# Hybrid RG-LRU and attention layer: Y units with both parts of h side by side, three orders moved

## The chip, the core and the metric

One NeuronCore of a Trainium2 chip runs the kernel. The metric is the device time of one execution in microseconds (us), the median of the runs. TensorE (PE) multiplies into eight banks of PSUM, VectorE (DVE), ScalarE (ACT) and GpSimd (POOL) work beside it, and SyncE (SP) issues the transfers. The engines run apart from each other and meet at semaphores.

## The reference

One layer on 256 tokens of width 1024, all in float32:

```
h = rms_norm(x);  xr, yg, q, k, v = split(h @ w_in)              # five parts of 512
xr = causal_conv4(xr);  r, i = sigmoid(xr @ w_a + b_a), sigmoid(xr @ w_i + b_i)
log_a = -8 * r * softplus(-lambda)
u = sqrt(-expm1(2 * log_a)) * (i * xr);   y_lru = scan(exp(log_a), u) * gelu(yg)
y_attn = causal attention of 8 heads of 64, with a slope per head
x = x + concat(rms_norm(y_lru), rms_norm(y_attn)) @ w_out
gate, val = split(causal_conv3(rms_norm(x) @ w_up));  x = x + (gelu(gate) * val) @ w_down
```

## The kernel before

All weights come as 94 "units" of 128 x 1024 numbers, in one stream and in the order of use: Q (units 0 to 3), K (4 to 7), X (8 to 11), Y (12 to 15), V (16 to 19), W_out (20 to 27), and then the feed-forward units. To keep float32 precision a product is made of three in a faster format: each operand is split in a high part and a low part, and the kernel adds high x high, low x high and high x low. The high part of a weight unit is a copy (ScalarE, line 381, or VectorE, line 691, for the units listed in VECTOR_HI), the low part is always VectorE's subtraction (line 703). Both lie in rings of six tiles, w_hi and w_lo. The activations h have their parts side by side in one tile, h_both, with h_hi and h_lo as its two halves.

Each engine has its order written out by hand, and everything within an engine runs in that order. What meets at the change:

- TensorE: `y_unit(c)` calls `cols_unit`, which for each of eight chunks issues the three products (`three`, lines 1062, 1063 and 1066) of 256 columns into one half of a bank; units 0 and 1 share bank 2, and 2 and 3 bank 3. Then V's units (`rows_unit`), the transposes of the last four heads' probabilities (`transpose_p`, line 1213) between V's units 1 and 2, the attention products (`attend`, line 1306), and W_out. The y half of W_out is units 20 to 23, twelve matmuls each; the attention half is units 24 to 27, where two pieces are made unit after unit (six matmuls each) and the other three afterwards. Before a unit, `split(u)` waits for its low part.
- ScalarE: the gates, decays, exponentials, the root (line 526), then gelu of Y straight from the two banks (line 530), copies of the transposed probabilities (line 475) and of V (line 543), and the high part of y for W_out (line 535).
- VectorE: low parts of the weights in the order of the units, with other work between: the shift of the scores (line 800), a chain of small operations for lambda (lines 840 to 850), the scaling of the last four heads (`row_scale`, lines 812 and 815), the lru product, scan and y product (lines 874, 876 and 880), sums, low parts of y and of the attention's output (lines 885 and 906), the four additions of the y half to x (`y_add`, line 919), and then the low parts of units 27 and 28 and the additions of the attention half (line 933).
- SyncE reloads a raw tile when VectorE has made the low parts of the units that lay in it.

Of the kernel before, what the change touches and what calls it, by code (L numbers as in the profile page):

```python
# [27 lines left out]
ALU = mybir.AluOpType  # L28
AX_X = mybir.AxisListType.X

P = 128
HALF = P // 2
D_MODEL = 1024
SEQ = 256
# [12 lines left out]
KC = D_MODEL // P  # L47
TT = SEQ // P
LC = LRU_WIDTH // P
# [3 lines left out]
RING = 6  # L53
# [7 lines left out]


U_Q, U_K, U_X, U_Y, U_V, U_O = 0, 4, 8, 12, 16, 20
VECTOR_HI = (1, 0, 2, 17, 18, 20, 21, 19, 22, 31)
VECTOR_AHEAD = (20, 21, 22, 31)
U_FFN = 28
U_SPARE = U_FFN + 2
# [41 lines left out]
def build_layer(nc, x, stream, params, gates, out):  # L109
    with ExitStack() as ctx:  # L110
# [3 lines left out]
        def sem(name):  # L114
            return ctx.enter_context(nc.semaphore(name))


        bank = [ctx.enter_context(nc.psum_tensor(f"bank{b}", [P, 512], F32)) for b in range(8)]
        raw = [sb(f"raw{r}", [P, 2 * UNIT]) for r in range(RAW)]
        w_hi = [sb(f"w_hi{r}", [P, UNIT], F32R) for r in range(RING)]  # L120
        w_lo = [sb(f"w_lo{r}", [P, UNIT], F32R) for r in range(RING)]
        x_tok = sb("x_tok", [P, TT, D_MODEL])
        h_both = sb("h_both", [P, KC, 2, SEQ], F32R)
        h_hi, h_lo = h_both[:, :, 0, :], h_both[:, :, 1, :]
        mix_hi = sb("mix_hi", [P, KC, SEQ], F32R)
        mix_lo = sb("mix_lo", [P, KC, SEQ], F32R)
# [5 lines left out]
        ygate = sb("ygate", [P, LC, SEQ])  # L132
# [61 lines left out]
        hi_done, lo_done, unit_used = sem("hi_done"), sem("lo_done"), sem("unit_used")  # L194
# [5 lines left out]
        own_hi, q_scale_done, f_added = sem("own_hi"), sem("q_scale_done"), sem("f_added")  # L200
# [4 lines left out]
        lam_exp, log_c_done = sem("lam_exp"), sem("log_c_done")  # L205
        decay_done, a2_done, one_m_a2, root_done = sem("decay_done"), sem("a2_done"), sem("one_m_a2"), sem("root_done")
        lru_in, scan_done = sem("lru_in"), sem("scan_done")
        ygate_done, y_done, y_sq_done, y_chunks = sem("ygate_done"), sem("y_done"), sem("y_sq_done"), sem("y_chunks")
        y_hi, wy_done = sem("y_hi"), sem("wy_done")
        mix_ready = sem("mix_ready")  # L210
# [31 lines left out]
        def by_chunk(tile):  # L242

            return tile[:, :].rearrange("p (kc n) -> p kc n", kc=KC)

        def up_bank(s, which):
# [2 lines left out]


        Q_ACC, K_ACC, X_ACC = bank[0:2], bank[2:4], bank[4:8]
        Y_ACC, V_ACC = bank[2:4], bank[4:6]
        QK_T = bank[0:4]
        S_BANK, P_BANK = (*bank[0:4], *bank[0:2], *bank[4:6]), (*bank[6:8], *bank[0:2])
        OUT_T, A_ACC = bank[5], (bank[4], bank[2])
# [2 lines left out]
        Y_PIECES = ((0, slice(0, 512), bank[0][:, 0:512]), (0, slice(512, 1024), bank[1][:, 0:512]),  # L258
                    (1, slice(0, 512), bank[6][:, 0:512]), (1, slice(512, 1024), bank[7][:, 0:512]))
# [10 lines left out]
        def hi_count(u):  # L270

            return u + 1 - sum(v <= u for v in VECTOR_HI)

# [24 lines left out]
        def slope(h):  # L298
            return 2.0 ** (-8.0 * (h + 1) / HEADS)
# [75 lines left out]
        def _(act):  # L375
# [131 lines left out]
            for n, c in enumerate(GATE_ORDER):  # L507
                act.wait_ge(gates_done, 2 * (n // 2) + 2)
                act.activation(gate_r[:, c, :], gate_acc(0, c), ACT.Sigmoid, bias=par[:, B_A + c:B_A + c + 1])
                for rows, swapped in ((slice(0, HALF), slice(HALF, P)), (slice(HALF, P), slice(0, HALF))):  # L510
                    ins = act.activation(gate_i[rows, c, :], gate_acc(1, c)[swapped, :], ACT.Sigmoid,
                                         bias=par[rows, B_I + c:B_I + c + 1])
# [13 lines left out]
            act.activation(flat(tanh_a), flat(tanh_a), ACT.Sqrt, scale=-1.0).then_inc(root_done, 1)  # L526

            for j in range(2):
                act.wait_ge(unit_used, U_Y + 2 * j + 2)
                act.activation(ygate[:, 2 * j:2 * j + 2, :], Y_ACC[j][:, :].rearrange("p (c t) -> p c t", c=2),  # L530
                               ACT.Gelu_apprx_tanh).then_inc(ygate_done, 1)
            for h in range(4, HEADS):
                p_out(h)
# [143 lines left out]
        def _(dve):  # L677
# [8 lines left out]
            def hi(u):  # L686

                dve.wait_ge(raw_landed[(u // 2) % RAW], 16 * (u // 2 // RAW + 1))
                if u >= RING:
                    dve.wait_ge(unit_used, u - RING + 1)  # L690
                dve.tensor_copy(w_hi[u % RING][:, :], raw_unit(u)).then_inc(own_hi, 1)  # L691

            def lo(u, it=None):

                if u in VECTOR_HI:
                    if u >= RING and u not in VECTOR_AHEAD:
                        hi(u)
                    dve.wait_ge(own_hi, VECTOR_HI.index(u) + 1)
                else:
# [6 lines left out]
            def los(*units):  # L706
                for u in units:
                    lo(u)
# [59 lines left out]
            def head_sums(g):  # L768
                dve.wait_ge(qk_sq, g + 1)
                dve.tensor_reduce(qk_ss[:, g, :], sq_tok.rearrange("p (h d) -> p h d", h=HEADS), AX_X,  # L770
                                  ALU.add).then_inc(qk_sum, 1)
# [22 lines left out]
            def shift(h):  # L794
                dve.wait_ge(scores, h + 1)
                if h == 0:
                    dve.wait_ge(dist_done, 1)
                for m in range(TT):
                    part = slice(KEY_AT[m], KEY_AT[m] + KEYS[m])
                    ins = dve.tensor_tensor_reduce(probs[h][:, part], S_BANK[h][:, part],  # L800
                                                   neg_dist[:, 2 * P - KEYS[m]:2 * P], -slope(h), 3.4e38, ALU.add,
                                                   ALU.min, neg_max[:, h, m:m + 1])
                ins.then_inc(shifted, 1)

            def row_reciprocals(h):
                dve.wait_ge(probs_done, TT * (h + 2))
                dve.reciprocal(row_rec[:, h:h + 2, :], row_sum[:, h:h + 2, :]).then_inc(row_rec_done, 1)

            def row_scale(h):
# [3 lines left out]
                for m in range(TT):  # L813
                    part = probs[h][:, KEY_AT[m]:KEY_AT[m] + KEYS[m]]
                    dve.tensor_scalar(part, part, row_rec[:, h, m:m + 1], None, ALU.mult).then_inc(vector_scaled, 1)

            head_sums(0)
            head_sums(1)
            head_norms(0, Q_ACC)
# [13 lines left out]
            row_reciprocals(0)  # L833
            conv_rest(3)
            row_reciprocals(2)
            los(15, 16)


# [9 lines left out]
            link(dve.tensor_scalar(lam_p, par[:, LAMBDA:LAMBDA + LC], -1.0, 0.0, ALU.mult, ALU.max))  # L848
            link(dve.scalar_tensor_tensor(lam_p, lam_s, 2.0, lam_p, ALU.mult, ALU.add))
            dve.tensor_scalar(log_c, lam_p, -LRU_C, None, ALU.mult).then_inc(log_c_done, 1)  # L850
            shift(4)
            shift(5)
            shift(6)
# [3 lines left out]
            dve.tensor_tensor(flat(gate_i), flat(gate_i), flat(xc), ALU.mult).then_inc(lru_in, 1)  # L857
            los(17, 18)
            hi(20)

            dve.wait_ge(a2_done, 1)
            dve.scalar_tensor_tensor(flat(tanh_a), flat(gate_r), 1.0, flat(tanh_a), ALU.add,
# [3 lines left out]
            hi(21)  # L866
            row_scale(6)
            row_scale(7)
            los(19)
            hi(22)  # L870

            dve.wait_ge(root_done, 1)
# [186 lines left out]
        def _(pe):  # L1059
# [8 lines left out]
            def split(u, it=None):  # L1068

                pe.wait_ge(lo_done, at_pass(it, LOOP_UNITS, lo_count(u)))  # L1070

            def cols_unit(u, acc, it=None, h_ready=None):

                split(u, it)
                whi, wlo = by_chunk(w_hi[u % RING]), by_chunk(w_lo[u % RING])
                for kc in range(KC):
                    if h_ready is not None:
                        pe.wait_ge(h_ready, KC + kc + 1)
                    ins = three(acc, whi[:, kc, :], wlo[:, kc, :], h_hi[:, kc, :], h_lo[:, kc, :],
                                kc == 0, kc == KC - 1)  # L1080
                ins.then_inc(unit_used, 1)
# [18 lines left out]
            def rows_unit(u, first_unit, banks):  # L1100

                split(u)
                for kc in (2 * (u - first_unit), 2 * (u - first_unit) + 1):
                    for m in range(TT):
                        ins = rows_product(u, kc, m, banks)
                ins.then_inc(unit_used, 1)
# [117 lines left out]
                ins.then_inc(gates_done, 1)  # L1224

            def y_unit(c):
                cols_unit(U_Y + c, Y_ACC[c // 2][:, SEQ * (c % 2):SEQ * (c % 2 + 1)])

            pe.wait_ge(hi_done, hi_count(U_K))
            for kc in range(2):  # L1230
                for m in range(TT):
                    cols, tok = slice(512 * kc, 512 * (kc + 1)), slice(P * m, P * (m + 1))
                    pe.matmul(K_ACC[m][:, :], h_hi[:, kc, tok], w_hi[U_K][:, cols], start=kc == 0, stop=False)
            split(U_K)
            for kc in range(2):
                for m in range(TT):
                    cols, tok = slice(512 * kc, 512 * (kc + 1)), slice(P * m, P * (m + 1))
                    pe.matmul(K_ACC[m][:, :], h_hi[:, kc, tok], w_lo[U_K][:, cols], start=False, stop=False)
                    ins = pe.matmul(K_ACC[m][:, :], h_lo[:, kc, tok], w_hi[U_K][:, cols], start=False, stop=False)
# [24 lines left out]
            pe.wait_ge(shifted, HEADS)  # L1264
            rows_unit(U_V, U_V, V_ACC)
            rows_unit(U_V + 1, U_V, V_ACC)
            for h in range(4, HEADS):
                transpose_p(h)
            rows_unit(U_V + 2, U_V, V_ACC)
            split(U_V + 3)  # L1270
            for m in range(TT):
                for k in range(2):
                    kc, cols, tok = KC - 2 + k, slice(512 * k, 512 * (k + 1)), slice(P * m, P * (m + 1))
                    at = (U_V + 3) % RING
                    ins = three(V_ACC[m][:, :], h_hi[:, kc, tok], h_lo[:, kc, tok],
                                w_hi[at][:, cols], w_lo[at][:, cols], False, k == 1)
# [37 lines left out]
            for h in range(HEADS):  # L1314
                ins = attend(h, 1)
# [2 lines left out]


            pe.wait_ge(shifted, HEADS)  # L1320
            for j in range(LC):
                if j == LC - 1:
                    out_sums()
                u = U_O + j
                split(u)
                for i in range(len(Y_PIECES)):
                    ins = y_piece(u, i)
                    if j == LC - 1 and i < len(Y_PIECES) - 1:
                        ins.then_inc(wy_done, 1)
                ins.then_inc(unit_used, 1)  # L1330
# [11 lines left out]
            for j in range(LC, KC):  # L1342
                split(U_O + j)
                for i in range(2):
                    ins = a_piece(U_O + j, i)
                    if j == KC - 1:
                        ins.then_inc(wout_done, 1)
            for i in range(2, len(A_PIECES)):
                if i == 3:
                    pe.wait_ge(out_summed, 2 * TT)  # L1350
                for j in range(LC, KC):
                    if i == 4 and j == LC:
                        transpose_f(0)
                    ins = a_piece(U_O + j, i)
# [175 lines left out]
```

## Time and profile before

| | |
|---|---|
| median of 3 runs | 290.03 us (289.96 to 290.14) |
| profiled execution | 290.13 us, of it 288.4 us span |
| TensorE busy | 284.1 us (99%), granted clock 1.00 of full speed |
| VectorE busy | 244.2 us (85%) |
| ScalarE busy | 202.9 us (70%) |
| HBM traffic | 52.23 MB, 181 GB/s over the span |

The span is what the profiler saw from the first to the last instruction; the 1.7 us around it belong to the execution too. Busy counts the time in which an engine had an instruction at work. Matmuls overlap, so their starts, not their durations, tell how fast they follow each other.

### The profile page before, as it was taken

The numbers are of one execution on the slowest core, as the hardware profiler recorded it, in microseconds if no ns is written. First come the engines' busy times: TensorE is split into PE (matmuls) and PEld (weight loads), VectorE is DVE, ScalarE is ACT, GpSimd is POOL, SyncE is SP. The second block draws the span as 40 slices with busy tenths as digits, with TensorE's granted clock in tenths as the row PEclk, the third lists the DMA queues.
The fourth block names the chain that finished last, engine by engine and source line by source line (L and its number), as shares of the span: only waits on it lengthen the run. The fifth ranks groups of instructions, "written<-read, shape, count | busy, mean of one in ns | idle before, by whom it ended". The sixth has DMA issues, their size and how long they took to land.

```text
span 288.4 us, 5012 instructions
## 1 busy us (share of the span) xinstructions
PE 284.1 (99%) x1642; PEld 246.6 (86%) x1642; DVE 244.2 (85%) x448; ACT 202.9 (70%) x389; POOL 11.4 (4%) x26
## 2 busy tenths in 40 slices
PE   8999999999999999999999999999999999999996
PEld 7688999898788999888888888888888888888885
DVE  2998898889999888999988788888888888888765
ACT  4893599999897687778676766667666666676540
POOL 3000004600000000000000000000000000000000
PEclk9999999999999999999999999999999999999999
DMA  7999950440365705375647474544647454100003
GB/s 276 428 419 419 398 186 7 148 145 14 134 228 209 257 38 164 130 291 166 278 145 287 148 261 177 160 162 152 252 145 291 145 181 178 77 0 0 0 0 145
DMA packets 8111, 52.23 MB, mean 181 GB/s; under 512 B 928, under 2 KB 1312, under 8 KB 2080
## 3 DMA queue, kind: packets, MB, share of 16 engines
q1 hardware_dynamic: 7920, 51.50, 48.1%
q0 software_dynamic: 176, 0.53, 0.5%
q8 instruction: 9, 0.15, 0.2%
q14 instruction: 6, 0.05, 0.0%
HBM read 50.98 MB, written 1.05 MB: 180 GB/s over the span
## 4 chain that ended last, share of the span: by engine, by line
PE 95%; DMA 2%; DVE 1%; ACT 1%; SPq 0%; issue 0%
PE bank L1419 25%; PE bank L1062 15%; PE bank L1063 14%; PE bank L1066 14%; PE bank L1423 13%; PE bank L1118 3%; PE bank L1372 3%; DMA x_tok<-in_x_dram 2%; PE bank L1383 1%; PE bank L1182 1%; PE bank L1306 1%; PE bank L1213 1%; PE bank L1222 1%; PE bank L1339 1%; PE bank L1176 1%; DVE w_hi L691 0%
## 5 line engine op out<-in xcount | busy, mean ns | idle before, releaser
L703 DVE TENSOR_TENSOR w_lo<-raw,w_hi 128x1024 fp32r<-128x1024 f32 x93 | 110.9, 1221 | 4.5 <-ACT w_hi L381 3.9
L381 ACT ACTIVATE w_hi<-raw 128x1024 fp32r<-128x1024 f32 x83 | 84.2, 1058 | 2.3 <-PE bank L1066 1.9
L1419 PE MATMUL bank<-h_both,w_hi 128*128 128x512 f32 x320 | 79.6, 391 | 0.0
L1419 PEld LDWEIGHTS bank<-h_both,w_hi 128*128 128x128 f32 x320 | 58.8, 188 | 11.3
L1423 PEld LDWEIGHTS bank<-h_both,w_lo 128*128 128x128 f32 x320 | 43.7, 191 | 3.1
L1423 PE MATMUL bank<-h_both,w_lo 128*128 128x256 f32 x320 | 44.7, 283 | 0.0
L614 ACT ACTIVATE tanh_a<-bank 128x256 f32<-128x256 f32 x44 | 16.7, 381 | 38.7 <-PE bank L1423 38.7
L1063 PE MATMUL bank<-w_lo,act_hi 128*128 128x512 f32 (+1 forms) x90 | 34.9, 388 | 0.0
L1062 PE MATMUL bank<-w_hi,act_hi 128*128 128x512 f32 (+1 forms) x90 | 34.9, 388 | 0.0
L1066 PE MATMUL bank<-w_hi,act_lo 128*128 128x512 f32 (+1 forms) x90 | 34.6, 385 | 0.0
L622 ACT ACTIVATE xc<-ygate,par 128x256 f32<-128x256 f32 x44 | 26.2, 596 | 4.2 <-DVE ygate L985 4.2
L985 DVE TENSOR_TENSOR ygate<-bank,tanh_a 128x256 f32<-128x256 f32 x44 | 18.6, 422 | 12.1 <-ACT tanh_a L614 12.0
L996 DVE SCALAR_TENSOR_TENSOR xc<-ygate,par,xc 128x254 f32<-128x254 f32 x44 | 21.3, 483 | 5.1 <-DVE xc L992 0.2
L992 DVE SCALAR_TENSOR_TENSOR xc<-ygate,par,xc 128x255 f32<-128x255 f32 x44 | 21.2, 481 | 3.2 <-ACT xc L622 3.2
L1066 PEld LDWEIGHTS bank<-w_hi,act_lo 128*128 128x128 f32 x90 | 16.9, 188 | 3.5
L1062 PEld LDWEIGHTS bank<-w_hi,act_hi 128*128 128x128 f32 x90 | 17.0, 189 | 2.9
L1063 PEld LDWEIGHTS bank<-w_lo,act_hi 128*128 128x128 f32 x90 | 17.0, 189 | 2.6
L1062 PE MATMUL bank<-h_both,w_hi 128*128 128x256 f32 x64 | 18.6, 291 | 0.0
L1063 PE MATMUL bank<-h_both,w_hi 128*128 128x256 f32 x64 | 18.1, 283 | 0.0
L1066 PE MATMUL bank<-h_both,w_lo 128*128 128x256 f32 x64 | 18.1, 283 | 0.0
L628 ACT ACTIVATE gate_r<-xc 128x256 f32<-128x256 f32 x22 | 9.2, 418 | 11.1 <-DVE xc L996 11.1
L1062 PE MATMUL bank<-w_hi,mix_hi 128*128 128x512 f32 (+1 forms) x36 | 13.5, 374 | 0.0
(193 smaller groups left out, 411.4 us busy)
## 6 DMA issues: line engine op xcount, KB each, us to landing
raw<-in_stream_dram SPq DMA_DIRECT2D x47, 1024.0 KB, 4.8
x_tok<-in_x_dram SPq DMA_DIRECT2D x2, 512.0 KB, 5.0
out_dram<-x_tok SPq DMA_DIRECT2D x3, 256.0 KB, 2.1
p_T<-in_gates_dram POOLq DMA_DIRECT2D x1, 512.0 KB, 9.5
out_dram<-x_tok SPq DMA_DIRECT2D x2, 128.0 KB, 2.0
par<-in_params_dram SPq DMA_DIRECT2D x1, 117.0 KB, 6.6
mix_g<-in_params_dram POOLq DMA_DIRECT2D x1, 4.0 KB, 5.6
```

The source lines that it names most:

```text
L381: act.activation(hi_tile(u)[:, :], raw_unit(u), ACT.Copy).then_inc(hi_done, 1)
L614: act.activation(cross[which][s % 2], up_bank(s, which)[:, SEQ:2 * SEQ], ACT.Copy).then_inc(cross_out, 1)
L622: act.activation((conv_g, conv_v)[which][s % 2], joined[which][s % 2], ACT.Identity, bias=par[:, bass.ds(col + FFN_B, 1)], scale=par[:, ba ...
L703: dve.tensor_tensor(w_lo[u % RING][:, :], raw_unit(u), hi_tile(u)[:, :].bitcast(F32), ALU.subtract).then_inc(lo_done, 1)
L985: dve.tensor_tensor(joined[which][s % 2], up_bank(s, which)[:, 0:SEQ], cross[which][s % 2], ALU.add).then_inc((joined_g, joined_v)[which], 1)
L992: dve.scalar_tensor_tensor(acc[:, 1:SEQ], joined[which][s % 2][:, 0:SEQ - 1], par[:, bass.ds(col + (FFN_W + 2 * STEPS), 1)], acc[:, 1:SEQ] ...
L996: dve.scalar_tensor_tensor(acc[:, 2:SEQ], joined[which][s % 2][:, 0:SEQ - 2], par[:, bass.ds(col + FFN_W, 1)], acc[:, 2:SEQ], ALU.mult, AL ...
L1062: pe.matmul(acc, lhs_hi, rhs_hi, start=first, stop=False, skip_group_check=resumed)
L1063: pe.matmul(acc, lhs_hi, rhs_lo, start=False, stop=False, skip_group_check=resumed)
L1066: return pe.matmul(acc, lhs_lo, rhs_hi, start=False, stop=last, skip_group_check=resumed)
L1419: pe.matmul(acc[:, :], whi[:, kc, :], h_both[:, kc, :, :].rearrange("p b t -> p (b t)"), start=kc == 0, stop=False)
L1423: ins = pe.matmul(acc[:, 0:SEQ], wlo[:, kc, :], h_hi[:, kc, :], start=False, stop=kc == KC - 1)
```

## The change

`y_unit` gets its own form: for each chunk one matmul with the high weights over all 512 columns of h_both (high and low part of h side by side, a whole bank), and then, for each chunk, one with the low weights over the high half. The bank then holds two parts, and VectorE adds them into `ygate` (`y_join`, a reduction over pairs). Unit c uses bank 2 + c % 2, so units 2 and 3 wait for the joins 0 and 1. ScalarE's gelu reads and writes `ygate`. VectorE makes join 0 ahead of the low parts of units 15 and 16, join 1 behind the lambda chain, and joins 2 and 3 behind the last scaling. The low part of unit 19 goes from behind that scaling to ahead of the wait for `a2_done`, and VECTOR_HI follows. The last transposes of the probabilities are issued behind V's third unit. The first unit of W_out is issued by kind: four matmuls high x high, four with the low weights, four with the low y.

```
-VECTOR_HI = (1, 0, 2, 17, 18, 20, 21, 19, 22, 31)
+VECTOR_HI = (1, 0, 2, 17, 18, 20, 19, 21, 22, 31)
-        Y_ACC, V_ACC = bank[2:4], bank[4:6]
+        Y_SIDES, V_ACC = bank[2:4], bank[4:6]
             for j in range(2):
-                act.wait_ge(unit_used, U_Y + 2 * j + 2)
-                act.activation(ygate[:, 2 * j:2 * j + 2, :], Y_ACC[j][:, :].rearrange("p (c t) -> p c t", c=2),
+                act.wait_ge(y_joined, 2 * j + 2)
+                act.activation(ygate[:, 2 * j:2 * j + 2, :], ygate[:, 2 * j:2 * j + 2, :],
                                ACT.Gelu_apprx_tanh).then_inc(ygate_done, 1)
+            def y_join(c):
+                dve.wait_ge(unit_used, U_Y + c + 1)
+                dve.tensor_reduce(ygate[:, c, :], Y_SIDES[c % 2][:, :].rearrange("p (b t) -> p t b", b=2), AX_X,
+                                  ALU.add).then_inc(y_joined, 1)
             row_reciprocals(2)
+            y_join(0)
             los(15, 16)
             dve.tensor_scalar(log_c, lam_p, -LRU_C, None, ALU.mult).then_inc(log_c_done, 1)
+            y_join(1)
             shift(4)
             los(17, 18)
             hi(20)
+            los(19)
             dve.wait_ge(a2_done, 1)
...
             row_scale(6)
             row_scale(7)
-            los(19)
+            y_join(2)
+            y_join(3)
             hi(22)
             def y_unit(c):
-                cols_unit(U_Y + c, Y_ACC[c // 2][:, SEQ * (c % 2):SEQ * (c % 2 + 1)])
+                u = U_Y + c
+                whi, wlo, acc = by_chunk(w_hi[u % RING]), by_chunk(w_lo[u % RING]), Y_SIDES[c % 2]
+                if c >= 2:
+                    pe.wait_ge(y_joined, c - 1)
+                pe.wait_ge(hi_done, hi_count(u))
+                for kc in range(KC):
+                    pe.matmul(acc[:, :], whi[:, kc, :], h_both[:, kc, :, :].rearrange("p b t -> p (b t)"),
+                              start=kc == 0, stop=False)
+                split(u)
+                for kc in range(KC):
+                    ins = pe.matmul(acc[:, 0:SEQ], wlo[:, kc, :], h_hi[:, kc, :], start=False, stop=kc == KC - 1)
+                ins.then_inc(unit_used, 1)
             rows_unit(U_V + 1, U_V, V_ACC)
+            rows_unit(U_V + 2, U_V, V_ACC)
             for h in range(4, HEADS):
                 transpose_p(h)
-            rows_unit(U_V + 2, U_V, V_ACC)
             split(U_V + 3)
...
             pe.wait_ge(shifted, HEADS)
-            for j in range(LC):
+            pe.wait_ge(y_hi, 1)
+            pe.wait_ge(own_hi, VECTOR_HI.index(U_O) + 1)
+            for lhs, rhs in ((mix_hi, w_hi), (mix_hi, w_lo), (mix_lo, w_hi)):
+                if rhs is w_lo:
+                    split(U_O)
+                elif lhs is mix_lo:
+                    pe.wait_ge(mix_ready, 1)
+                for m, cols, acc in Y_PIECES:
+                    ins = pe.matmul(acc, lhs[:, 0, P * m:P * (m + 1)], rhs[U_O % RING][:, cols],
+                                    start=rhs is w_hi and lhs is mix_hi, stop=False)
+            ins.then_inc(unit_used, 1)
+            for j in range(1, LC):
```

## Rows read from the trace of the kernel before

**Rows 1.** The page, busy time of each engine, share of span, instructions.

```profile
PE 284.1 (99%) x1642; PEld 246.6 (86%) x1642; DVE 244.2 (85%) x448; ACT 202.9 (70%) x389; POOL 11.4 (4%) x26
```

**Rows 2.** TensorE's waits, whole span: waiter, releaser, total us, times, longest.

```profile
PE bank L1149 <- DVE ones L738: 1.1, 1, 1.1
PE bank L1160 <- ACT decay L403: 0.2, 1, 0.2
```

**Rows 3.** TensorE's timeline: start us, duration us, engine, line, operation.

```profile
46.29 0.28 PE L1062 MATMUL bank<-h_both,w_hi 128*128 128x256 f32 x1
...
49.05 0.28 PE L1066 MATMUL bank<-h_both,w_lo 128*128 128x256 f32 x1
...
59.92 0.36 PE L1062 MATMUL bank<-h_both,w_hi 128*128 128x256 f32 x1
...
62.88 0.40 PE L1062 MATMUL bank<-w_hi,h_both 128*128 128x512 f32 x1
...
78.00 0.50 PE L1062 MATMUL bank<-w_hi,mix_hi 128*128 128x512 f32 x1
```

**Rows 4.** TensorE's timeline, one gate unit of the feed-forward stage.

```profile
113.78 2.00 PE L1419 MATMUL bank<-h_both,w_hi 128*128 128x512 f32 x8
115.62 1.12 PE L1423 MATMUL bank<-h_both,w_lo 128*128 128x256 f32 x8
116.57 2.00 PE L1419 MATMUL bank<-h_both,w_hi 128*128 128x512 f32 x8
```

**Rows 5.** Groups of VectorE instructions: count, busy us, mean ns, idle before.

```profile
L770 DVE TENSOR_REDUCE small<-p_T 128x8 f32<-128x512 f32 x4 | 2.7, 686 | 1.5 <-ACT p_T L450 1.5
...
L919 DVE SCALAR_TENSOR_TENSOR x_tok<-bank,small,x_tok 128x512 f32<-128x512 f32 x1 | 0.8, 752 | 0.0
...
L985 DVE TENSOR_TENSOR ygate<-bank,tanh_a 128x256 f32<-128x256 f32 x44 | 18.6, 422 | 12.1 <-ACT tanh_a L614 12.0
```

**Rows 6.** VectorE's timeline, 48 to 65 us; in brackets the idle time.

```profile
48.94 2.36 DVE L703 TENSOR_TENSOR w_lo<-raw,w_hi 128x1024 fp32r<-128x1024 f32 x2 [0.22 <-ACT w_hi L381]
...
55.16 0.29 DVE L800 CUSTOM_DVE_ANT_0 qk_tok<-bank,neg_dist 128x128 f32<-128x128 f32 x1 [0.41 <-PE bank L1182]
...
64.21 1.23 DVE L862 SCALAR_TENSOR_TENSOR tanh_a<-gate_r,tanh_a 128x1024 f32<-128x1024 f32 x1 [1.27 <-ACT gate_r L522]
```

**Rows 7.** VectorE at the lru product, and engines' busy time (PE, PEld, DVE, ...) over 64.21:94.42.

```profile
68.59 0.69 DVE L691 CAST w_hi<-raw 128x1024 fp32r<-128x1024 f32 x1
...
71.06 1.22 DVE L874 TENSOR_TENSOR gate_r<-tanh_a,gate_i 128x1024 f32<-128x1024 f32 x1
...
64.21:94.42 30.21, 30.21 (x161) 24.62 (x161) 29.79 (x49) 26.50 (x57) 0.00 (x0) 1.00 0.41 148
```

**Rows 8.** VectorE's timeline, 89 to 100 us.

```profile
89.42 2.73 DVE L919 SCALAR_TENSOR_TENSOR x_tok<-bank,small,x_tok 128x512 f32<-128x512 f32 x4
92.07 2.35 DVE L703 TENSOR_TENSOR w_lo<-raw,w_hi 128x1024 fp32r<-128x1024 f32 x2
94.52 1.41 DVE L933 SCALAR_TENSOR_TENSOR x_tok<-bank,small,x_tok 128x512 f32<-128x512 f32 x2
...
99.28 0.48 DVE L933 SCALAR_TENSOR_TENSOR x_tok<-bank,small,x_tok 128x256 f32<-128x256 f32 x1 [0.61 <-PE bank L1066]
```

**Rows 9.** TensorE's weight loads around the start of W_out's unit 27.

```profile
93.12 0.19 PEld L1066 LDWEIGHTS bank<-w_hi,mix_lo 128*128 128x128 f32 x1
93.35 0.19 PEld L1062 LDWEIGHTS bank<-w_hi,mix_hi 128*128 128x128 f32 x1
```

**Rows 10.** ScalarE's timeline, the gelus and the high parts of y.

```profile
71.37 1.09 ACT L530 ACTIVATE ygate<-bank 128x512 f32<-128x512 f32 x2
...
76.11 0.91 ACT L535 ACTIVATE mix_hi<-ygate,par 128x256 fp32r<-128x256 f32 x2 [0.16 <-DVE ygate L880]
```

**Rows 11.** All engines' timeline near 9 us: a weight load that waited for VectorE.

```profile
7.98 1.23 DVE L703 TENSOR_TENSOR w_lo<-raw,w_hi 128x1024 fp32r<-128x1024 f32 x1
...
9.28 0.19 PEld L1096 LDWEIGHTS bank<-w_lo,h_both 128*128 128x128 f32 x1 [0.24 <-DVE w_lo L703]
```

More of the change, by code:

```diff
@@ L207, in build_layer @@
         lru_in, scan_done = sem("lru_in"), sem("scan_done")
+        y_joined = sem("y_joined")
         ygate_done, y_done, y_sq_done, y_chunks = sem("ygate_done"), sem("y_done"), sem("y_sq_done"), sem("y_chunks")
```

## The prediction

> **What bounds the kernel now.** I read the busy line of the page first [rows 1]: TensorE is busy 284.1 of 288.4 us and nothing else comes near. Then TensorE's own waits [rows 2]: the only long one is 1.1 us at the very start. From there to the end TensorE never stands still for another engine, so one microsecond less of matmuls is one microsecond less of time, and one microsecond of new waiting on TensorE is one more. The question for this change is therefore double: how much TensorE work it takes out, and whether an engine that feeds TensorE becomes late. VectorE is the one that gets new work, so I read its timeline from 48 to 99 us next [rows 6, 7, 8], and then the place where its last product before the feed-forward stage is used [rows 9].
>
> **What the Y units gain.** A Y unit is now 24 matmuls of 256 columns: unit 0 starts at 46.29 us and its last matmul at 49.05 us, so with one more step of 0.12 us it takes 2.88 us [rows 3]. (Unit 3, from 59.92 to 62.88 us, takes 2.96 us: a first matmul behind a different kind costs some 0.1 us more, before and after alike.) The new form is 8 matmuls of 512 columns (both parts of h side by side) and 8 of 256. The same form with the same tiles runs in the feed-forward stage: 113.78 to 115.62 to 116.57 us, 1.84 + 0.95 = 2.79 us [rows 4]. So each unit gives back 2.88 - 2.79 = 0.09 us, four give 0.36 us. It removes a third of the instructions but hardly any columns: 24 x 256 = 6144 against 8 x 512 + 8 x 256 = 6144. The gain is the step overhead alone.
>
> The Trainium skill ("TensorE: Matmul & The Clock Gate", Back-to-back issue gap) gives columns/2.4 GHz plus 2.5 ns per isolated matmul. By it the old unit is 24 x 109 = 2.62 us and the new one 8 x 216 + 8 x 109 = 2.60 us, a gain of 0.08 us for four units (an estimate from that page), against 0.36 us by the rows.
>
> **The two other TensorE edits** move work and take none away. The last transposes of the probabilities are 12 matmuls between V's units 2 and 3 instead of between 1 and 2: the same count with one restart in either place. W_out's unit 0 by kind is the same 12 matmuls in another order; it only asks less at its start: the scaled y and the high weights, not the low weights and low y. It could gain only if TensorE waited there, and it does not (matmul at 78.00 us with no wait named) [rows 3]. Both at 0 (bounds -0.05 to +0.1 us, the extra cost of a first matmul).
>
> **What VectorE gets.** Four reductions that read 512 numbers of a bank and write 256. The trace has none of this shape. The nearest rows [rows 5]: the reduction of 512 numbers from SBUF, 686 ns; an operation that reads 512 numbers of a bank, 752 ns; and, if only the outputs counted, the addition of 256 pairs, one of them in a bank, 422 ns. Two neighbours overlap by 0.09 us (two of 1.22 us take 2.35) [rows 8], so the step is 0.60, 0.66 or 0.34 us. I take 0.61 us: a reduction consumes one number at a time in the row that I have, and 512 is what it reads. Downward bound 0.34, upward 0.80 us, since 256 short sums might each cost something that 8 long ones don't show.
>
> The Trainium skill speaks against the cheap end ("VectorE: DVE Perf Modes", The perf-mode tier table: `tensor_reduce` has only the one-element-per-cycle form for any type and place). By it the price goes by the 512 inputs, 533 ns and a start; by the output count it would be half.
>
> **Where this lands on VectorE, in its order.** (a) The first join stands ahead of the low parts of units 15 and 16, which start at 48.94 us [rows 6], and must wait for unit 0's last matmul: 46.29 + 2.79, and 0.16 more until a matmul of 0.28 us with a step of 0.12 has ended, with its signal about 49.28 us. So 0.34 us of waiting and 0.61 us of work: +0.95. Behind it stand the low parts, the lambda chain and the shifts. (b) The second join, behind that chain, adds 0.61; the 0.41 us that VectorE waited for scores at 55.16 us goes: +1.15. (c) In front of 64.21 us VectorE waited 1.27 us for the squared decay; the low part of unit 19 (1.9 us), moved ahead of it, fills this: +1.15 - 1.27 - 0.08 (the overlap) = -0.20. (d) Joins 2 and 3, behind the last scaling: +1.22. Sum at the lru product now at 71.06 us [rows 7]: 0.34 + 4 x 0.61 - 0.41 - 1.35 = **+1.02 us**. In general four steps minus 1.42 us.
>
> **Is a VectorE that is 1.02 us late hidden?** Up to 93 us I find cover. The last scaling is late by 1.6 us: -0.20 from (c), and +1.8 for unit 19, whose copy (0.69 us) and low part (1.2 us) now go before it [rows 7]. The transposes that need it move later by one V unit, 12 matmuls of 512 columns at 1.84/8 = 0.23 us, 2.8 us. The second gelu waits for join 3, which ends one copy of 0.6 us ahead of the lru product, near 72.08 - 0.6 = 71.5 us; ScalarE starts the gelus at 71.37 us [rows 10], so at most 0.2 us, inside its later slack. The y product is 1.02 us late, so ScalarE's first high part, at 76.11 us with 0.48 us, ends at 77.6 us; TensorE, 0.36 us early, asks at 78.00 - 0.36 = 77.64 us. Tight, but just met; this is the place where the order by kind pays for itself, since the low weights are only ready about a microsecond later.
>
> But the lateness does not go away. From 64.21 to 94.42 us VectorE is busy 29.79 of 30.21 us [rows 7]; nothing absorbs it. At its end stands the low part of unit 27 (the last of W_out), the first of the pair that starts at 92.07 us, ending at 93.29 us [rows 8]. TensorE needs it for unit 27, whose first weight load is at 93.35 us [rows 9], 0.06 us later. How soon can a load follow? Early in the trace one did wait for such a low part: it ended at 7.98 + 1.23 = 9.21 us and the load began at 9.28 us, 0.07 us later [rows 11]. So the kernel of before has no margin here at all, though no wait shows. With 1.02 us of lateness TensorE stands still at unit 27 until about 94.4 us, having arrived 0.36 us early: a new wait of some 1.4 us, of which 0.36 only eats the gain. Net: **+1.0 us**.
>
> Afterwards TensorE runs full again, and everything in the norm stage hangs on its pieces. There VectorE had 0.61 us of waiting for TensorE, at 99.28 us [rows 8], so its own lateness of 1.02 us sinks to TensorE's and no second stall builds up; I add 0 (bound +0.1). After that the feed-forward loop has the same cover as before.
>
> **Sum.** -0.36 (Y units) + 0 + 0 + 1.38 (wait at unit 27) = +1.02 us. The profiled execution took 290.13 us around a span of 288.4; it becomes about 291.15 with a span of 289.4. The runs' median is 290.03, so 291.05 us, +0.35%. A change of 0.2% (0.58 us) is what this kernel's measurement tells from none.
>
> **The rivals.**
> 1. The lateness decides (mine): four steps of 0.50 to 0.80 us give a lateness of 0.58 to 1.78 us, thus 290.6 to 291.8 us. For it: the closed timeline and the missing margin. Chance 0.62.
> 2. Part or all is hidden: the joins cost by outputs, 0.34 us each, the lateness falls to -0.06 us, and 289.97 us results; or a cover that I don't see takes it all and only the Y gain is left, 289.67 us. For it: the lateness is a difference of terms of over a microsecond. Against it: the margin of nothing, so the step would have to be under 0.5 us. Chance 0.26, nearly all within 0.2%.
> 3. The joins are dear: each short sum costs extra, steps near 0.9 us or more; 4 x 0.9 - 1.42 = 2.2 us, 292.2 us. For it: the only reduction in the trace makes 8 sums of 64, not 256 of 2. Chance 0.07.
> 4. Faster by over 0.58 us: the wide matmuls would have to save more than the rows show. It decides if four Y units save 0.6 us or more, 0.15 us each, that is 2.73 us a unit and less, and the lateness is hidden as well; 289.4 us. Against it: the feed-forward row with the same form. Chance 0.05.
>
> **Numbers.** Faster 0.05 (case 4). Within 0.2%: case 2 and a sliver of case 1 near its low end, 0.28. Slower: the rest of case 1 and case 3, 0.67. Within case 1 alone the range is 290.6 to 291.8. For 8 in 10 I take case 1 and nearly all of 2: 289.6 to 291.9 us.
>
> **What would show it.** Right: a Y unit of 2.8 us; four reductions of about 0.69 us on VectorE; the wait of TensorE named first on VectorE's low part at line 703, some 1.4 us, in the middle of W_out's second half; the lru product about 1 us later than before; no wait ahead of W_out's unit 0 beyond 0.2 us. Wrong: no TensorE wait between 60 and 100 us (then case 2 or 4), reductions of 0.4 us, or a wait at W_out's unit 0 or at the attention products that is larger than that at unit 27; then ScalarE's chain, not VectorE's, is what I mis-sized.

## The result and the profile after

The changed kernel takes 290.96 us (median of 8 runs, 290.88 to 291.09) against 290.06 us for the kernel before on the same chip (8 runs, 289.96 to 290.14): ratio 1.0030 with a 95% interval of 1.0021 to 1.0039. It is 0.90 us slower.

The page of the profiled execution: busy time by engine, and the chain that ended last.

```profile
span 289.2 us, 4954 instructions
PE 283.6 (98%) x1610; PEld 244.3 (84%) x1610; DVE 246.1 (85%) x452; ACT 202.5 (70%) x389; POOL 11.1 (4%) x26
...
PE 80%; DVE 14%; DMA 2%; issue 1%; ACT 1%; SPq 0%; DVEq 0%
```

The same chain before:

```profile
PE 95%; DMA 2%; DVE 1%; ACT 1%; SPq 0%; issue 0%
```

TensorE has 32 instructions less and is busy for 0.5 us less, VectorE has four more and 1.9 us more [rows 1]; yet the span grew by 0.8 us. The chain that ended last now spends 14% of the span on VectorE, where it was 1%.

TensorE's waits over the whole span, and then those of its weight loads from 85 to 100 us.

```profile
PE bank L1159 <- DVE ones L739: 1.1, 1, 1.1
PE bank L1072 <- DVE w_lo L704: 0.7, 1, 0.7
PE bank L1170 <- ACT decay L404: 0.5, 1, 0.5
...
```

```profile
PEld bank L1072 <- DVE w_lo L704: 1.1, 1, 1.1
```

Against [rows 2] there is one new wait behind the first 12 us, on a low part; all the others lie ahead of anything that was changed (the one for `decay`, 0.2 us before, stands at 6 us). The load of the weights ahead of a matmul shows it best: 1.1 us. The matmul's own row says only 0.7 us, because the matmul before it is still counted busy for its last 0.4 us.

TensorE's weight loads and matmuls around that wait.

```profile
92.96 0.19 PEld L1076 LDWEIGHTS bank<-w_hi,mix_lo 128*128 128x128 f32 x1
...
93.18 0.39 PE L1076 MATMUL bank<-w_hi,mix_lo 128*128 128x512 f32 x1
94.29 0.19 PEld L1072 LDWEIGHTS bank<-w_hi,mix_hi 128*128 128x128 f32 x1 [1.14 <-DVE w_lo L704]
94.29 0.50 PE L1072 MATMUL bank<-w_hi,mix_hi 128*128 128x512 f32 x1 [0.72 <-DVE w_lo L704]
...
94.62 0.40 PE L1073 MATMUL bank<-w_lo,mix_hi 128*128 128x512 f32 x1
```

It is unit 27's first load, which was at 93.35 us [rows 9]. (Unit 27 is the last unit of W_out; W_out's unit 0 is unit 20 of the stream.)

VectorE's rows that answer to [rows 6 to 8]: the joins (line 820), the lru product (line 884) and the low parts of units 27 and 28 (line 704).

```profile
49.42 0.69 DVE L820 TENSOR_REDUCE ygate<-bank 128x256 f32<-128x512 f32 x1 [0.57 <-PE bank L1247]
50.02 2.54 DVE L704 TENSOR_TENSOR w_lo<-raw,w_hi 128x1024 fp32r<-128x1024 f32 x2
...
55.70 0.68 DVE L820 TENSOR_REDUCE ygate<-bank 128x256 f32<-128x512 f32 x1
...
65.85 1.22 DVE L871 SCALAR_TENSOR_TENSOR tanh_a<-gate_r,tanh_a 128x1024 f32<-128x1024 f32 x1
...
70.22 1.28 DVE L820 TENSOR_REDUCE ygate<-bank 128x256 f32<-128x512 f32 x2
71.42 0.68 DVE L692 CAST w_hi<-raw 128x1024 fp32r<-128x1024 f32 x1
72.02 1.22 DVE L884 TENSOR_TENSOR gate_r<-tanh_a,gate_i 128x1024 f32<-128x1024 f32 x1
...
93.02 2.35 DVE L704 TENSOR_TENSOR w_lo<-raw,w_hi 128x1024 fp32r<-128x1024 f32 x2
```

The four joins as a group:

```profile
L820 DVE TENSOR_REDUCE ygate<-bank 128x256 f32<-128x512 f32 x4 | 2.7, 685 | 0.6 <-PE bank L1247 0.6
```

A join's record is 0.69 us and the next starts 0.60 us after it: 70.22 to 71.42 us for two. The lru product went from 71.06 to 72.02 us, +0.96, and the low part of unit 27 from 92.07 to 93.02 us, +0.95: what VectorE was late at 72 us it was late at 93 us.

TensorE's timeline: Y units 0 and 3, and W_out's unit 0 by kind.

```profile
46.42 2.00 PE L1243 MATMUL bank<-h_both,w_hi 128*128 128x512 f32 x8
48.27 1.11 PE L1247 MATMUL bank<-h_both,w_lo 128*128 128x256 f32 x8
...
59.84 2.09 PE L1243 MATMUL bank<-h_both,w_hi 128*128 128x512 f32 x8
61.77 1.12 PE L1247 MATMUL bank<-h_both,w_lo 128*128 128x256 f32 x8
62.72 0.40 PE L1072 MATMUL bank<-w_hi,h_both 128*128 128x512 f32 x1
...
77.83 1.20 PE L1350 MATMUL bank<-w_hi,mix_hi 128*128 128x512 f32 x4
78.87 1.07 PE L1350 MATMUL bank<-w_lo,mix_hi 128*128 128x512 f32 x4
79.78 1.07 PE L1350 MATMUL bank<-w_hi,mix_lo 128*128 128x512 f32 x4
```

**A ruler for the rest.** Executions differ in how soon the first tokens and weights arrive: unit 0 of Y starts at 46.42 us here and at 46.29 us before [rows 3], with nothing changed ahead of it. So I measure from TensorE's second set of transposes to the first wide matmul of the feed-forward stage, the "stretch". The rows of its start, first before, then after:

```profile
10.91 1.09 PE L1160 MATMUL bank<-ident,gate_i 128*128 128x128 f32 x8
```

```profile
11.04 1.09 PE L1170 MATMUL bank<-ident,gate_i 128*128 128x128 f32 x8 [0.16 <-ACT gate_i L404]
...
114.62 2.00 PE L1451 MATMUL bank<-h_both,w_hi 128*128 128x512 f32 x8
```

Before: 113.78 - 10.91 = 102.87 us [rows 4]. After: 103.58 us, +0.71. Behind it nothing more is lost: the first wide matmul and the last matmul of the kernel are both 0.84 us later. The span's +0.8 is the 0.71 and 0.13 of a later start. The median says +0.90; the 0.2 us between it and the stretch are left open by one execution of each.

### The profile page after: what moved, and what is told of

It reads as the page before. It is cut to its first block, busy times and chain, and to the rows that moved or that the text cites. A ratio compares the mean times of both kernels' runs of the same rounds, so it can differ in the third digit from the quotient of the medians.

```text
span 289.2 us, 4954 instructions
## 1 busy us (share of the span) xinstructions
PE 283.6 (98%) x1610; PEld 244.3 (84%) x1610; DVE 246.1 (85%) x452; ACT 202.5 (70%) x389; POOL 11.1 (4%) x26
## 4 chain that ended last, share of the span: by engine, by line
PE 80%; DVE 14%; DMA 2%; issue 1%; ACT 1%; SPq 0%; DVEq 0%
PE bank L1451 25%; PE bank L1455 13%; PE bank L1072 10%; PE bank L1073 10%; PE bank L1076 10%; DVE w_lo L704 4%; PE bank L1128 3%; PE bank L1404 3%; DMA x_tok<-in_x_dram 2%; PE bank L1415 1%; DVE w_hi L692 1%; DVE x_tok L929 1%; DVE ygate L820 1%; DVE tanh_a L886 1%; PE bank L1243 1%
## 5 line engine op out<-in xcount | busy, mean ns | idle before, releaser
L1455 PE MATMUL bank<-h_both,w_lo 128*128 128x256 f32 x320 | 44.6, 282 | 0.0
L1072 PE MATMUL bank<-w_hi,mix_hi 128*128 128x512 f32 (+1 forms) x32 | 11.9, 371 | 0.7 <-DVE w_lo L704 0.7
L1073 PE MATMUL bank<-w_lo,mix_hi 128*128 128x512 f32 (+1 forms) x32 | 11.6, 363 | 0.0
L1076 PE MATMUL bank<-w_hi,mix_lo 128*128 128x512 f32 (+1 forms) x32 | 11.6, 363 | 0.0
L1015 DVE TENSOR_TENSOR gate_i<-gate_r,xc 128x256 f32<-128x256 f32 x22 | 9.4, 426 | 2.3
```

The source lines that it names most:

```text
L1072: pe.matmul(acc, lhs_hi, rhs_hi, start=first, stop=False, skip_group_check=resumed)
L1073: pe.matmul(acc, lhs_hi, rhs_lo, start=False, stop=False, skip_group_check=resumed)
L1076: return pe.matmul(acc, lhs_lo, rhs_hi, start=False, stop=last, skip_group_check=resumed)
L1455: ins = pe.matmul(acc[:, 0:SEQ], wlo[:, kc, :], h_hi[:, kc, :], start=False, stop=kc == KC - 1)
```

## The experiments

Twelve kernels. Each time is the median of 5 to 11 runs; "stretch" is its profiled execution against the 102.87 us of before. The kernel before took 290.08, 290.10 and 290.10 us beside the three sets (e1 to e4; e5 to e7 and e12; the rest); the changed kernel's own figure stands beside a fourth, at 290.06 us.

| run | us | stretch | 95% interval of the ratio |
|---|---|---|---|
| changed kernel | 290.96 | +0.71 | 1.0021 to 1.0039 |
| e1, unit 27 first | 290.44 | +0.19 | 1.0003 to 1.0021 |
| e2, joins 2 and 3 twice | 291.94 | +1.94 | 1.0045 to 1.0073 |
| e3, before with one reduction | 290.51 | +0.49 | 1.0009 to 1.0027 |
| e4, the same, unit 27 first | 290.48 | +0.39 | 1.0001 to 1.0019 |
| e5, unit 19 back | 291.12 | +1.10 | 1.0023 to 1.0047 |
| e6, W_out's unit 0 by piece | 290.87 | +0.73 | 1.0016 to 1.0037 |
| e7, transposes back | 291.15 | +0.94 | 1.0022 to 1.0049 |
| e12, joins at half length | 289.87 | -0.28 | 0.9983 to 1.0001 |
| e8, unit 27 first, join 0 later | 290.19 | -0.03 | 0.9996 to 1.0014 |
| e9, and units 28 and 29 later | 289.95 | -0.26 | 0.9985 to 1.0003 |
| e10, e8 by piece | 290.50 | +0.31 | 1.0005 to 1.0023 |
| e13, Y units alone | 291.25 | +1.11 | 1.0026 to 1.0054 |

The change of the median and that of the stretch differ by -0.08 us (e2, e5) to +0.19 us (the changed kernel), so neither is to be read finer than 0.1 to 0.2 us.

**e1: take the wait at unit 27 away**, with the same instructions in another order.

```
-            los(24, 25, 26)
+            los(24, 25, 26, 27)
...
-            los(27, U_FFN)
+            los(U_FFN)
```

> The changed kernel with one order moved: VectorE makes the low part of unit 27 right behind those of 24 to 26, ahead of the four additions of the y half, and no longer behind them. The same instructions. Lateness theory: the low part is then some 2.6 us earlier, TensorE finds it ready, the wait at unit 27 goes and the Y units' gain of 0.3 us is left: 289.7 to 290.0 us; the norm stage, with VectorE still 0.8 us late there, may take back 0.1 to 0.3. Rival (the loss is made elsewhere, in the Y units, the joins' waits or W_out's unit 0, and the wait at unit 27 only shows it): the time stays at 290.9 to 291.0 us and another wait appears.

290.44 us: half of the loss is gone, less than I expected (289.7 to 290.0 us). The wait at unit 27 is gone and no new one stands ahead of 97 us, and up to the first transposes of the norm TensorE has its gain of 0.3 us. The rest was lost behind them. TensorE's timeline of this run, and one row each of ScalarE's and VectorE's:

```profile
98.60 1.05 PE L1371 MATMUL bank<-ident,decay 128*128 128x128 f32 x8
...
100.93 2.50 PE L1404 MATMUL bank<-h_both,w_hi 128*128 128x256 f32 x16
103.26 1.12 PE L1404 MATMUL bank<-h_both,w_spare 128*128 128x256 f32 x8
104.26 1.09 PE L1371 MATMUL bank<-ident,gate_i 128*128 128x128 f32 x8
```

```profile
99.13 0.63 ACT L577 ACTIVATE p_T<-x_tok 128x512 f32<-128x512 f32 x1 [0.63 <-DVE x_tok L943]
```

```profile
100.14 1.64 DVE L969 SCALAR_TENSOR_TENSOR h_both<-bank,par,h_both 128x128 fp32r<-128x128 f32 x6 [0.65 <-ACT h_both L595]
```

From the first set of transposes to the second it took 5.66 us, where both other kernels took 5.19: the sixteen early products start 2.33 us ahead of the next group, not 1.92, since each waits in the code for one of VectorE's low parts of h (the trace gathers the sixteen in one row and names no wait). VectorE had itself stood still for 0.65 us there: its late addition (line 943) held up ScalarE's squares, behind which ScalarE makes the high parts of h that VectorE needs. So the lateness of 0.8 us, no longer stopped at unit 27, meets its next consumer, and by a way through ScalarE. The rival, that the time stays at 290.9 us and another wait appears ahead, is out; so is my "0.1 to 0.3".

**e2: more of the cause.**

```
+                if c >= 2:
+                    dve.tensor_reduce(q_T[:, c, :], Y_SIDES[c % 2][:, :].rearrange("p (b t) -> p t b", b=2), AX_X,
+                                      ALU.add)
```

> The changed kernel with joins 2 and 3 each made twice (the first time into a free tile): 2 more reductions of 0.60 us on VectorE, the output is the same. Lateness theory: no cover anywhere behind them, so the whole 1.2 us reaches the end: 292.1 to 292.2 us, with the wait at unit 27 grown from 1.1 to 2.3 us. Rival (part of VectorE's lateness is taken up before it reaches TensorE): under 291.6 us.

291.94 us, +0.98 over the changed kernel, and its stretch is +1.23 longer: two steps of 0.60 are 1.20. By the stretch there is no cover behind them; the median is 0.15 us short of the 292.1 that I expected, and well above the rival's 291.6. But the wait did not grow where I put it: at unit 27 it is 1.3 us, and the remainder is met earlier, at the attention products (0.4 us, for ScalarE's copies, which stand behind the gelu of join 3) and at W_out's unit 0 (3.36 us from the attention products' start to it, 2.75 in the changed kernel: 0.6 us). TensorE pays the lateness once, at the first places that need it, and the later ones see the rest.

**e3 and e4: the kernel before with one reduction**, and nothing of the change; e4 with the order of e1 on top.

```
             row_scale(7)
+            dve.tensor_reduce(q_T[:, 0, :], x_tok[:, 0, 0:512].rearrange("p (b t) -> p t b", b=2), AX_X, ALU.add)
             los(19)
```

> The kernel of before with a single extra reduction of 512 numbers to 256 (SBUF to a free tile, about 0.6 us) on VectorE, behind the last scaling. Nothing of the change in it. Theory of no margin at unit 27: a TensorE wait of about 0.6 us appears there and the time grows by 0.5 to 0.6 us, to 290.6 us. Rival (the kernel of before has cover that the change used up otherwise): 290.0 to 290.2 us.

> The run before with the low part of unit 27 ahead of the four additions as well. Theory: the extra 0.6 us are hidden again, 290.0 to 290.1 us. Rival (the next consumer of VectorE is as close): 290.4 us or more, with the wait in the norm stage.

e3: 290.51 us, +0.43, with +0.49 in the stretch: a single 0.6 us of VectorE work costs 0.4 to 0.5 us in a kernel whose trace shows no TensorE wait behind its first 7 us. e4: 290.48 us, not the 290.0 to 290.1 that I expected. Its trace says why; TensorE's waits in e3 (e4 has the same row):

```profile
PE bank L1063 <- DVE mix_lo L886: 0.3, 1, 0.3
```

The kernel before has a second place with little margin, W_out's unit 0: each of its pieces waits for the low part of y (`mix_lo`) ahead of its three products. That low part and the unit's first load, before and then in e3:

```profile
77.13 0.48 DVE L885 SCALAR_TENSOR_TENSOR mix_lo<-ygate,par,mix_hi 128x256 fp32r<-128x256 f32 x1
78.00 0.19 PEld L1062 LDWEIGHTS bank<-w_hi,mix_hi 128*128 128x128 f32 x1 [0.17 <-issue]
```

```profile
77.36 0.48 DVE L886 SCALAR_TENSOR_TENSOR mix_lo<-ygate,par,mix_hi 128x256 fp32r<-128x256 f32 x1
77.95 0.19 PEld L1063 LDWEIGHTS bank<-w_hi,mix_hi 128*128 128x128 f32 x1 [0.50 <-issue]
```

In e3 the load follows the low part's end by 0.11 us; before it came 0.39 us behind it, so the margin was 0.28 us. Of VectorE's 0.6 us of lateness 0.3 to 0.4 us reach TensorE there in both runs, and at unit 27 e3 loses 0.1 to 0.2 more, behind a wait of 0.3 us at its load. So the lack of margin that I found at unit 27 was real, and it was not the only narrow place. In e4, which makes unit 27 first, the norm stage takes nothing: 5.19 us between its two sets of transposes. The new order alone is thus not what cost e1 its time there.

**e12: less of the cause.** The joins only copy the first side; the product with the low part of h is left out of Y.

```
-                dve.tensor_reduce(ygate[:, c, :], Y_SIDES[c % 2][:, :].rearrange("p (b t) -> p t b", b=2), AX_X,
-                                  ALU.add).then_inc(y_joined, 1)
+                dve.tensor_copy(ygate[:, c, :], Y_SIDES[c % 2][:, 0:SEQ]).then_inc(y_joined, 1)
```

> The changed kernel whose joins only copy the 256 columns of the first side of the bank (the product with the low part of h is left out of Y): the same four places and waits, about 0.35 us each instead of 0.60. Lateness theory: 4 x 0.25 = 1.0 us less lateness than the measured 0.8, so nothing reaches unit 27 and the Y units' gain is left: 289.7 to 289.9 us, without a wait at unit 27. Rival (the extra waits of the joins, not their length, cost the time): 290.6 us or more.

VectorE's timeline in this run, joins 2 and 3, the lru product, and the first additions behind unit 27:

```profile
69.49 0.75 DVE L820 COPY ygate<-bank 128x256 f32<-128x256 f32 x2
...
70.76 1.22 DVE L883 TENSOR_TENSOR gate_r<-tanh_a,gate_i 128x1024 f32<-128x1024 f32 x1
...
94.58 1.41 DVE L942 SCALAR_TENSOR_TENSOR x_tok<-bank,small,x_tok 128x512 f32<-128x512 f32 x2 [0.46 <-PE bank L1075]
```

289.87 us: with the same four joins, waits and places, but 0.33 us instead of 0.60 each, VectorE waits for TensorE again (0.46 us) and the stretch is 0.28 us shorter than before. (The median is 0.23 us below before, but the interval of the ratio still holds 1.) That is the whole gain of the Y units, and the 0.27 us by which each real join is longer are the whole cost: with 1.1 us less to do VectorE is late at no place where TensorE needs it.

**e5, e6, e7, e13: undo the three moves**, one at a time and together.

```
e5:
-            hi(20)
-            los(19)
+            hi(20)
...
             y_join(3)
+            los(19)
e6 (W_out's unit 0 by piece: the three products of one piece, then of the next):
-            pe.wait_ge(y_hi, 1)
...
-            for j in range(1, LC):
+            for j in range(LC):
e7:
-            rows_unit(U_V + 2, U_V, V_ACC)
             for h in range(4, HEADS):
                 transpose_p(h)
+            rows_unit(U_V + 2, U_V, V_ACC)
```

> The changed kernel with the low part of unit 19 (and its copy) back behind the last scaling, behind joins 2 and 3; VECTOR_HI follows. Lateness theory: VectorE comes to the wait for the squared decay some 0.3 us before it is met, the 1.8 us of unit 19 fall behind it, and the lru product starts about 0.35 us later than in the changed kernel; no cover behind it: 291.2 to 291.4 us. Rival (moving unit 19 only shifted work about and is worth nothing): 290.9 to 291.0 us.

> The changed kernel with W_out's unit 0 by piece again, as before. Lateness theory: TensorE now waits some 0.4 to 0.5 us at that unit for the low weights and the low y, but it waits 1.1 us for unit 27's low part later, and that wait shrinks by the same: 290.9 to 291.0 us. Rival (each wait counts by itself): 291.4 us.

> The changed kernel with the last transposes of the probabilities between V's units 1 and 2 again. Lateness theory: TensorE waits about 1.1 us there for the last scaling, which ends at 70.3 us, and comes to unit 27 just when its low part is done; the wait moves, the time grows by 0 to 0.25 us: 290.95 to 291.2 us. Rival (waits add up): 292.0 us.

> Only the Y units and their joins; unit 19, the transposes and W_out's unit 0 stand as before. Lateness theory: the lateness of the run with unit 19 back, 1.2 us, decides alone; the wait at W_out's unit 0 is taken up by it and the scaling is early enough for the transposes: 291.1 to 291.3 us. Rival (the three moves were each worth something): 291.8 us or more.

Measured 291.12, 290.87, 291.15 and 291.25 us. In e6 TensorE's wait reads so:

```profile
PE bank L1072 <- DVE mix_lo L895: 0.8, 1, 0.8
```

It is 0.8 us, more than the 0.4 to 0.5 I expected, and costs nothing: the stretch is +0.73 against +0.71 us, and the wait at unit 27 shrank to 0.3 us. In e7 TensorE's weight loads wait for the last two scalings:

```profile
69.45 0.31 PEld L1223 LDWEIGHTS bank<-ident,p_T 128*128 128x128 f32 x3 [0.91 <-DVE p_T L816]
70.11 0.31 PEld L1223 LDWEIGHTS bank<-ident,v_tok 128*128 128x128 f32 x3 [0.35 <-DVE v_tok L816]
```

The attention products start 1.23 us later in the stretch than in the changed kernel, a little more than the 1.1 us that unit 27 then no longer costs, and the whole stretch grows by 0.23 us. In e5 the stretch grows by 0.39 us, as the lateness argument has it (0.35); the medians differ by 0.16 us only and 291.12 us is below the 291.2 to 291.4 that I expected, so it is between 0.2 and 0.4. e13, with all three undone, is by its stretch no worse than e5 (+1.11, +1.10): 291.25 us. So the Y units and joins alone lose 1.1 to 1.2 us. Undone alone, unit 19's move is worth 0.2 to 0.4 us, the transposes' 0.2, and the order by kind nothing; all three together give back 0.3 to 0.4 us.

**e8, e9, e10: the lateness out of the way.** e8 is e1 with join 0 behind units 15 and 16; e9 also sets the low parts of units 28 and 29 behind work of the norm; e10 is e8 with W_out's unit 0 by piece, as in e6.

```
e8:
-            y_join(0)
             los(15, 16)
+            y_join(0)
e9, beside e8:
-            los(U_FFN)
             dve.wait_ge(y_added, len(Y_PIECES))
...
             f_mean(0)
-            los(U_FFN + 1)
+            los(U_FFN)
             f_norm(0)
             f_add(2)
+            los(U_FFN + 1)
```

> The changed kernel with unit 27's low part ahead of the four additions, and join 0 behind the low parts of units 15 and 16, where TensorE's first Y unit is long done: the 0.35 us that VectorE stood still for it go, and the lateness falls from 0.8 to about 0.45 us. Lateness theory: the norm stage, which took back 0.47 us of TensorE's time in the run with unit 27 first alone, takes back 0.1 to 0.2: 289.9 to 290.1 us. Rival (what the norm stage takes is not VectorE's lateness but the new order there): the same 290.4 us as that run.

> The run before with the low part of unit 28 behind the first two additions of the attention half, and that of unit 29 behind the third: the norm's chain goes ahead of weights that are needed only ten us later. Lateness theory: nothing of the lateness is left on the path and the Y units' 0.3 us come out: 289.75 to 289.9 us, faster than both kernels. Rival (a low part set between the additions delays the norm's chain instead): 290.1 us or more.

> The kernel with unit 27 first and join 0 later, with W_out's unit 0 by piece again. Now no later wait takes up what is lost there. Theory: TensorE waits about 0.5 us for the low y at unit 20, and the time is 0.3 to 0.5 us above that kernel's. Rival (the order by kind is worth nothing in any setting, as it was in the changed kernel): the same time.

e8: 290.19 us, where 289.9 to 290.1 was expected; the norm's stretch between the two sets of transposes is 5.41 us (5.66 in e1, 5.19 before), so less lateness, less taken, and the rival is out (e4 says the same of the order). e9, TensorE's and VectorE's timelines:

```profile
98.92 1.03 PE L1371 MATMUL bank<-ident,decay 128*128 128x128 f32 x8
...
104.10 1.05 PE L1371 MATMUL bank<-ident,gate_i 128*128 128x128 f32 x8
```

```profile
94.35 1.41 DVE L942 SCALAR_TENSOR_TENSOR x_tok<-bank,small,x_tok 128x512 f32<-128x512 f32 x2 [0.40 <-PE bank L1076]
```

5.18 us again, VectorE waits for TensorE ahead of the norm, and the stretch is 0.26 us shorter than before. The median, 289.95 us, is 0.15 us below before, but the interval of the ratio (0.9985 to 1.0003) holds 1: the runs don't tell it from before, the gain stands in the trace alone, and it just misses the 289.75 to 289.9 that I expected. It is 1.0 us faster than the changed kernel. e10: 290.50 us, 0.31 above e8, with a wait of 0.6 us at unit 20. The order by kind, worth nothing in e6, is worth 0.3 us once no later wait takes it up.

## Why the prediction came out, step by step

The forecast was +1.0 us with 291.05 us; measured were +0.90 us and 290.96 us, by the mechanism that it names. The sum fits the medians better than the trace: the stretch grew by 0.71 us where the forecast has 1.02, 0.2 us from the lateness and 0.1 from a restart that it doesn't have. Its terms:

- **Bound and margin.** TensorE had no wait in the trace of before, and yet no margin at unit 27. e3 confirms that little VectorE work can be added. It also shows what my text missed: W_out's unit 0 had a margin of 0.28 us only, for the low y. I had written of it only that no wait was named there, which is the reading that I had rejected for unit 27.
- **The Y units.** Forecast 0.36 us, shown 0.29: from the start of each unit to the next kind of matmul the four are 0.08, 0.07, 0.06 and 0.08 us shorter (unit 0 to the gates 2.97 to 2.89 us; unit 3 59.92 to 62.88, now 59.84 to 62.72). I had taken 0.09 for all four. This shortfall costs the sum nothing: as long as TensorE waits at unit 27, the net is VectorE's lateness, whatever the Y units give.
- **The price of a join.** Forecast 0.61 us, shown 0.60, and by the 512 numbers read. This case agrees with the rule quoted from the Trainium skill ("VectorE: DVE Perf Modes", The perf-mode tier table): 256 short sums cost 0.685 us, 8 long ones 0.686 [rows 5].
- **The lateness.** Forecast 1.02 us; shown 0.96, of which 0.13 came with that execution's later start, so 0.83. Join 0 started where I had put it (49.42 - 0.13 = 49.29 us, forecast 49.28). The term mis-sized by 0.13 us is the time between joins 0 and 1: 5.81 us before (48.94 to 54.75), 5.68 after (50.02 to 55.70), which I took as fixed. Of it 0.09 us is the overlap of neighbours: where a wait vanishes the next instruction starts 0.09 us ahead of the last one's end. I took that off at the squared decay (the 0.08 in (c)) and forgot it at the scores' wait in (b). The rest is four joins of 0.60 us, not 0.61, and 0.02 us.
- **The wait.** Forecast 1.38 us at unit 27, shown 1.14. From it follows the net: the load there came 0.94 us later than before, and by the third matmul this was 0.84 us (94.02 to 94.86), 0.71 without the later start. A restarted matmul begins together with its load, which gives 0.1 us back. I had no term for that.
- **Cover up to 93 us.** It held for all that I named: the transposes, the gelus (71.44 us, 1.16 us for both), and W_out's unit 0, at 77.83 us with no wait for another engine named. Without the two moves TensorE would have waited: 0.8 us at W_out's unit 0 (e6), 1.2 us ahead of the transposes (e7).
- **Afterwards.** "Its own lateness sinks to TensorE's" held: 5.19 us between the two sets of transposes. But only because TensorE had been stopped at unit 27; e1 shows the same lateness costing 0.47 us there when it had not.
- **The moves at 0.** Right for by-kind in this setting (e6), and wrong as a statement on its worth: 0.3 us in e10. The transposes' 0 holds as a term of the sum in the same way, with the move made; the move itself is worth 0.2 us against a changed kernel without it (e7).

The rivals: hidden lateness (2) would have needed joins of a third of a microsecond; e12 made them so and got 289.87 us, where (2) had 289.97. The dear joins (3) are out by the reductions' row. Wide matmuls that save more (4) are out by 0.29 us.

What stays open: 0.2 us between the medians' +0.90 and the stretch's +0.71. In e2 and e5 the median's change is 0.08 us smaller than the stretch's; single profiled executions don't settle it.

## What to carry to other kernels

A trace in which the bounding engine never waits says nothing about how close it is to waiting: for each product it takes from another engine, compare that product's end with the start of the load that needs it, all the way down, and move work onto the other engine only against the smallest of these distances. Waits that stand behind one another on one late engine don't add: an earlier wait that is smaller than the last costs nothing (e6), one that is larger costs little more than its excess (e7), a move that shortens the smaller one is worth nothing until the last is gone (e6 against e10), and the one that is removed hands its lateness to the next (e1). Saving instructions without saving columns bought 0.07 us a unit here, and the 0.60 us of joining the two sides cost eight times that.

## What the runs showed of the hardware

- A reduction over pairs that lie 256 columns apart in a bank of PSUM runs at the speed of one over 64 neighbours in SBUF: 0.685 against 0.686 us for 512 numbers. I had kept 0.80 us open for it.
- TensorE's restart behind the wait: load and matmul both start at 94.29 us and the next matmul at 94.62, 0.33 us later, where in the running stream the load leads its matmul by 0.22 us (92.96 to 93.18) and the matmuls follow each other by 0.23 us.
- Two low parts took 2.54 us behind join 0, where the same pair took 2.36 us before [rows 6]; e1 shows 2.53 again. It is 2.35 us behind e12's shorter join and 2.36 us where the pair stands ahead of join 0 (e8). GpSimd scaled probabilities in that stretch in all of them, so its work alone doesn't explain the difference; what does was not tried.
